# One attention tile fewer projected ahead of the attention slots, the other five spaced five slots apart

## The chip, the cores and the metric

The kernel runs on the 8 cores of one Trainium2 chip. Each core has its own engines: TensorE (PE in the profile, with PEld for its weight loads), VectorE (DVE), ScalarE (ACT), GpSimd (POOL) and SyncE (SP). The metric is the device time of the slowest core in microseconds (us), lower is better. Times inside the trace are us from the start of the core's span, core 0 unless another is named.

## The reference, cut to what matters

One layer of a hybrid encoder: a layer norm, one input projection, two mixers on the same rows (sliding-window attention and an RWKV-7 recurrence), an output projection, a norm, and a channel mixer. The change touches only the attention mixer:

```python
q, k, v = split_cols(p_att, ATT_SIZES)                 # 1024, 128, 128 columns
q = rope(q.reshape(B, T, ATT_HEADS, HEAD_DIM), pos)    # 16 heads of 64
k = rope(k.reshape(B, T, ATT_KV_HEADS, HEAD_DIM), pos) # 2 heads
# each 64-frame chunk of queries sees its own and the two chunks before it (192 keys)
s = jnp.einsum('bnqkgd,bnskd->bnkgqs', qc, kb) * ATT_SCALE
p = sink_softmax(s, sinks)                             # max, exp, sum with a learned sink
o = jnp.einsum('bnkgqs,bnskd->bnqkgd', p, vb)
```

The prompt has 4 streams of 2048 frames, the sample 8 streams of 32 frames.

## The kernel before, in words

A core walks 16 tiles of 128 frames of a prompt stream (`NT` = 2048 frames, four groups of 512) and one short sample tile, "s". Everything runs in stages that are closed on every engine: `end("mix")` and `begin("mix")` make each engine wait for all the others.

**The mix stage** is a table of 351 rounds, `ROUNDS`. Each round lists steps; every engine's program goes through the rounds and issues its own part of each step, so the table is the order of every engine's queue. It holds the input projections and the RWKV recurrence. Step Q is the norm of the recurrence's output (four parts, lines 1806 to 1814 on DVE; the last of them multiplies by a gate that PE forms from `lor` and `lg` in the bank `pPS`). Steps A, from round 319 on, project attention tiles ahead of time: those in `NEARLY`, by `att_steps`.

**Projecting a tile** is one step "kv" (16 matmuls of 256 columns, keys and values) and four steps "q" (each 8 matmuls of 512 columns, half of the contraction for half of the heads). I call each of these five a *piece*. The read of a piece is: DVE multiplies keys, or a finished half of the queries, by the rotary table (`att_turned`, lines 1851 and 1852, `ropeA`, `ropeB`), ScalarE copies the values (line 1366, `vt_seq`), and GpSimd combines (lines 2223 and 2224, `ktb`, `qtok`). Then steps "kt" and "qt" turn (transpose) the result on PE, and ScalarE or DVE copies it to `kT_seq` or `qT` (lines 1372, 1377, 1857). Tile 11 is the last of `NEARLY`. Its rows of the input are `h2c`; tiles 12 to 15 read `hT`.

**The attention stage** is a second table, `ASLOTS`, of 39 slots, for 36 units (a chunk of queries and one group of 8 heads). Unit x has its scores "sc" in its slot, its softmax normalisation "nr" in the next, the turn "tr" of its probabilities in the one after, and its product with the values "pv" in the fourth. On PE a slot is: scores (`pVB` or `pIP`), a piece if the slot has one (`pPS`), two turns of `Pn` (`pR` and `pVA`), values (`pVC`), and then "kt" or "qt", if due. On ScalarE it is: the exponentials of the unit just scored (line 1420), the value copy of a "kv", the copy `PT` of the first turn (line 1429), and the copy to `MA` (line 1442). On DVE: the row maximum (line 1898) and two small operations, the rotary products, the copy `PT` of the second turn (line 1918).

**PSUM banks.** In the mix stage the pieces alternate between two banks (ring `IP`) and kt and qt between the two banks of ring `TT`. In the attention stage all pieces share the one bank `pPS` (ring `PJ`), and kt and qt take the next of the two banks `pR` and `pVA` that the turns use too (ring `RT`):

```python
def att_ring(t):
    return RINGS["IP"] if t in NEARLY else RINGS["PJ"]
def turn_ring(t):
    return RINGS["TT"] if t in NEARLY else RINGS["RT"]
```

In the words that follow, slot n is slot n of `ASLOTS`. Before the change, tile 12 has kv and its first query piece in slot 2, three more query pieces in slots 3 to 5, kt in slot 4 and qt in slots 6 and 8; tiles 13, 14 and 15 do the same 6, 12 and 18 slots later.

Of the kernel before, what the change touches and what calls it, by code (L numbers as in the profile page):

```python
# [198 lines left out]


ATILES = [6, 7, "s"] + list(range(8, 16))
NEARLY = ATILES[0:7]
A_AT = BASE[3] + 80


def att_steps():

    out, order = {}, []
    for t in NEARLY:
        order += [("kv", t, 0)] + ([("q", t, i) for i in range(4)] if t != 6 else [])  # L210
# [104 lines left out]
def att_slots():  # L315


    slots = {}

    def put(i, item):  # L320
        slots.setdefault(i, []).append(item)
    start = {t: 2 + 6 * n for n, t in enumerate(ATILES[len(NEARLY):])}
    place = {}
    for x in AUNITS:
        place[x] = max(len(place), start.get(x[0], -7) + 7)
    end = max(place.values()) + 4
    for i in range(end):
        for x, p in place.items():
            if i == p:
                put(i, ("sc", x))  # L330
        for x, p in place.items():
            if i == p + 1:
                put(i, ("nr", x))
        for t, s0 in start.items():
            if i == s0:
                put(i, ("kv", t))
            if s0 <= i < s0 + 4:
                put(i, ("q", t, i - s0))
        for x, p in place.items():
            if i == p + 2:  # L340
                put(i, ("tr", x))
        for x, p in place.items():
            if i == p + 3:
                put(i, ("pv", x))
        for t, s0 in start.items():
            if i == s0 + 2:
                put(i, ("kt", t))
            if i == s0 + 4:
                put(i, ("qt", t, 0))
            if i == s0 + 6:  # L350
                put(i, ("qt", t, 1))
    return [slots.get(i, []) for i in range(end)]


ASLOTS = att_slots()


# [25 lines left out]
def build(table):  # L383
# [325 lines left out]
# [6 lines that stand above are left out]
# [1890 lines left out]
```

## Time and profile before

| | |
|---|---|
| median of 3 runs | 2584.96 us (2555.23 to 2762.41) |
| the profiled execution, its own time | 2551.14 us |
| its span, core 0 (the slowest) | 2549.6 us |
| PE busy | 2129.4 us, 84% of the span |
| DVE, ACT, POOL busy | 54%, 43%, 23% |
| granted TensorE clock, core 0 | 0.912 of full |

The span is the time from the first to the last instruction of a core; the profiled execution's own time is 1.5 us more. A share of busy time is an average over all stages and says little of one of them; the stage that the change touches ends at 1398.40 us and begins, on the attention side, at 1225.40 us.

### The profile page before, as it was taken

To read this page: it belongs to the slowest core of one execution; us is meant where nothing else is said; L and a number is where in the kernel's file an instruction comes from. 1 tells how busy PE (TensorE), PEld (TensorE's weight loads), DVE (VectorE), ACT (ScalarE), POOL (GpSimd) and SP (SyncE) were. 2 spreads that over 40 slices of the span, in tenths; PEclk is the share of its full clock that TensorE was granted. 3 is DMA by queue.
4 is the path that set the end of the run, shared out by engine and by line. 5 is a ranking of instruction groups with operands and counts; after the bars stand their busy time and mean duration, and the time that the engine had idled before them with its cause. 6 is when DMAs were issued, how large, how long until landed. Compare 5 with 4: busy or idle time off the path is not lost.

```text
span 2549.6 us, 59609 instructions; the slowest of 8 cores (2530.2 to 2549.6 us)
## 1 busy us (share of the span) xinstructions
PE 2129.4 (84%) x23004; PEld 1274.4 (50%) x23196; DVE 1370.5 (54%) x2958; ACT 1085.5 (43%) x2119; POOL 585.5 (23%) x696
## 2 busy tenths in 40 slices
PE   1767777678787788888788986999999999999994
PEld 0334444445444344444344444666666666666662
DVE  2556566545565455644455348666631166665457
ACT  2666576555654455532356126333310033333124
POOL 0333234323332333322243330100001000001000
PEclk9888799878898888989785998999999999999997
DMA  5332344333432224240001432644334544444644
GB/s 126 84 76 44 73 88 93 68 84 68 84 60 43 51 52 78 42 113 1 12 11 26 67 56 48 108 73 71 65 63 75 95 75 72 73 73 66 105 84 144
DMA packets 62134, 177.90 MB, mean 70 GB/s; under 512 B 11968, under 2 KB 20832, under 8 KB 58880
## 3 DMA queue, kind: packets, MB, share of 16 engines
q0 software_dynamic: 41088, 139.15, 32.8%
q1 hardware_dynamic: 20768, 34.93, 4.1%
q8 instruction: 188, 3.08, 0.5%
q14 instruction: 90, 0.74, 0.1%
HBM read 300.40 MB, written 12.79 MB: 123 GB/s over the span
## 4 chain that ended last, share of the span: by engine, by line
PE 67%; DVE 12%; ACT 10%; issue 8%; DMA 2%; POOL 1%; DVEq 0%; ACTq 0%; SPq 0%; POOLq 0%
PE pIP L752 22%; PE pVB L752 10%; PE pPS L752 8%; PE pVA L752 6%; PE pVC L752 5%; PE pR L752 5%; PE pVA L753 3%; PE pVB L753 3%; PE pVC L753 2%; DVE WT L1765 2%; PE pR L753 1%; ACT WT L1313 1%; DMA S_s<-swkv_in 1%; ACT P L1420 1%; ACT VT L1318 1%
## 5 line engine op out<-in xcount | busy, mean ns | idle before, releaser
L752 PE MATMUL pIP<-hT,wsl 128*128 128x512 bf16 (+2 forms) x1675 | 371.3, 362 | 42.6 <-issue 18.6
L752 PEld LDWEIGHTS pIP<-hT,wsl 128*128 128x128 bf16 x1840 | 147.3, 103 | 208.0 <-issue 111.1
L752 PE MATMUL pIP<-h1T,wsl 128*128 128x354 bf16 (+1 forms) x1056 | 167.6, 317 | 20.6 <-ACT h1T L1486 20.6
L2139 POOL DMA_DIRECT2D wsl<-w_up x88 | 46.5, 531 | 550.1 <-PE pIP L752 188.9
L1765 DVE TENSOR_TENSOR WT<-pVB,WT 128x512 bf16<-128x512 f32 (+1 forms) x131 | 89.2, 681 | 148.8 <-PE pVB L753 135.6
L752 PE MATMUL pVB<-h1T,wsl 128*128 128x354 bf16 (+1 forms) x1056 | 165.7, 314 | 2.9 <-DVE acc L2034 2.9
L752 PEld LDWEIGHTS pIP<-h1T,wsl 128*128 128x128 bf16 x1056 | 103.2, 98 | 80.2 <-issue 21.5
L753 PE MATMUL pVA<-Lk,WT 64*64 64x64 bf16 (+1 forms) x2624 | 75.7, 199 | 80.9 <-ACT WT L1313 78.3
L752 PEld LDWEIGHTS pVB<-h1T,wsl 128*128 128x128 bf16 x1056 | 102.6, 97 | 60.8 <-issue 3.2
L753 PEld LDWEIGHTS pVA<-Lk,WT 64*64 64x64 bf16 (+1 forms) x2624 | 58.9, 112 | 141.8 <-issue 141.7
L2125 POOL DMA_DIRECT2D wsl<-w_rw x98 | 57.4, 588 | 269.4 <-PE pIP L752 186.7
L1310 ACT CAST Lk<-pVA 128x512 bf16<-128x512 f32 (+1 forms) x164 | 94.8, 578 | 53.1 <-PE pVA L753 52.3
L753 PE MATMUL pVB<-WT,Lk 64*64 64x128 bf16 (+2 forms) x3152 | 111.6, 214 | 2.9 <-DVE W L1742 1.2
L1313 ACT CAST WT<-pVB 128x512 bf16<-128x512 f32 (+1 forms) x131 | 76.2, 582 | 87.2 <-DVE WT L1765 80.6
L2143 POOL DMA_DIRECT2D wsl<-w_dn x64 | 34.2, 539 | 340.4 <-PE pVB L752 104.1
L2206 POOL TENSOR_TENSOR S_p<-St,PC 128x256 f32<-128x256 f32 x64 | 53.0, 829 | 254.8 <-DVE St L1796 219.4
L1505 ACT ACTIVATE acc<-pVA,cvb,cvw 128x352 f32<-128x352 f32 (+1 forms) x33 | 21.3, 645 | 202.8 <-PE pVA L752 178.6
L753 PEld LDWEIGHTS pVB<-WT,Lk 64*64 64x64 bf16 (+1 forms) x3152 | 88.7, 116 | 22.8 <-issue 22.5
L752 PE MATMUL pIP<-cb,xnb 128*128 128x128 bf16 (+1 forms) x272 | 34.1, 288 | 78.8 <-ACT xnb L1219 55.5
L752 PE MATMUL pVA<-h1T,wsl 128*128 128x354 bf16 (+1 forms) x528 | 84.7, 312 | 1.4 <-DVE acc L2034 1.4
L752 PE MATMUL pPS<-h1T,wsl 128*128 128x354 bf16 (+1 forms) x528 | 84.7, 312 | 0.0
L752 PE MATMUL pR<-h1T,wsl 128*128 128x354 bf16 (+1 forms) x528 | 84.7, 312 | 0.0
(535 smaller groups left out, 4913.5 us busy)
## 6 DMA issues: line engine op xcount, KB each, us to landing
wsl<-w_rw POOLq DMA_DIRECT2D x98, 512.0 KB, 5.5
wsl<-w_up POOLq DMA_DIRECT2D x88, 512.0 KB, 6.2
wsl<-w_dn POOLq DMA_DIRECT2D x64, 352.0 KB, 5.8
xt<-xseq SPq DMA_DIRECT2D x16, 1024.0 KB, 5.2
wsl<-w_out POOLq DMA_DIRECT2D x16, 512.0 KB, 6.1
wab<-w_att POOLq DMA_DIRECT2D x5, 1024.0 KB, 13.1
h1T<-w_dn POOLq DMA_DIRECT2D x12, 352.0 KB, 17.9
y_main<-RB SPq DMA_DIRECT2D x8, 352.0 KB, 2.3
```

The source lines that it names most:

```text
L752: return pe.matmul(out, lhsT, rhs, start=start, stop=stop)
L753: return pe.matmul(out, lhsT, rhs, start=start, stop=stop, tile_position=pos)
L1310: act.copy(Lk[k % 2][:, :, 0:C], c3(VA.at(("A", k) + K)[:, 0:512], NCH)[:, :, 0:C]).then_inc(*s.inc("act_done", ("L", k) + K, ("rd", ("A", ...
L1313: act.copy(WT[k % 2][:, :, 0, 0:C], c3(VB.at(("B", k) + K)[:, :], NCH)[:, :, 0:C]).then_inc(*s.inc("act_done", ("W", k) + K, ("rd", ("B", ...
L1318: act.copy(VTu[:, :, x, :], c3(VC.at(("tr", x) + K)[:, :], NCH)).then_inc(*s.inc("act_done", ("rd", ("tr", x) + K), *([("VTd",) + K] if x ...
L1420: act.activation(pf[:, i, 0:nk], pb[:, i * 256:i * 256 + nk], AF.Exp, bias=st["nm"][:, i:i + 1], scale=ATT_SCALE, accum_out=st["den"][:, i ...
L1505: act.activation(acc[:, 0:n], pb[:, 2:2 + n], AF.Identity, bias=cvb[:, ft:ft + 1], scale=cvw[:, ft, 2:3]).then_inc(*s.inc("act_done", ("cv ...
L1765: dve.tensor_tensor(dst, c3(VB.at(("B", k) + K)[:, :], NCH)[:, :, 64:64 + C], WT[(k - 1) % 2][:, :, 1, 0:C], ALU.add).then_inc(*s.inc("dve ...
L2125: pool.dma_start(out=wsl[q % NWB][:], in_=w_rw[tile_of(nm, u)]).then_inc(*s.inc("w_slot%d" % (q % NWB), ("wrw", q), by=16))
L2139: pool.dma_start(out=wsl[slot][:], in_=w_up[x[1]]).then_inc(*s.inc("w_slot%d" % slot, ("ld",) + x, by=16))
L2143: pool.dma_start(out=dst, in_=src).then_inc(*s.inc("w_slot%d" % slot if slot < NSLOT else "w_keep%d" % (slot - NSLOT), ("ld",) + x, by=16))
L2206: pool.tensor_tensor(st, St[:, 0:w_, :], b3(pc_, 64), ALU.mult).then_inc(*s.inc("pool_done", ("S32",) + K))
```

## The change

Tile 11 leaves `NEARLY`, so it is projected in the attention slots. The five tiles 11 to 15 start at slots 0, 5, 10, 15 and 20 (it was four tiles at 2, 8, 14 and 20). Their kv piece stands alone in the first slot, and the four query pieces in the four slots behind it; qt follows one slot later than before relative to the start, kt is where it was. There are still 39 slots, and each unit is in the same slot as before.

```diff
 ATILES = [6, 7, "s"] + list(range(8, 16))
-NEARLY = ATILES[0:7]
+NEARLY = ATILES[0:6]
...
-    start = {t: 2 + 6 * n for n, t in enumerate(ATILES[len(NEARLY):])}
+    start = {t: 5 * n for n, t in enumerate(ATILES[len(NEARLY):])}
...
-        place[x] = max(len(place), start.get(x[0], -7) + 7)
+        place[x] = max(len(place), start.get(x[0], -8) + 8)
...
-            if s0 <= i < s0 + 4:
-                put(i, ("q", t, i - s0))
+            if s0 < i <= s0 + 4:
+                put(i, ("q", t, i - s0 - 1))
...
             if i == s0 + 2:
                 put(i, ("kt", t))
-            if i == s0 + 4:
+            if i == s0 + 5:
                 put(i, ("qt", t, 0))
-            if i == s0 + 6:
+            if i == s0 + 7:
                 put(i, ("qt", t, 1))
```

What this does to the queues is seen best on PE. First the end of the mix stage and the first slots, before (`pIP<-wab,h2c` are pieces, `pVB<-cb,qtok` and `pVB<-cb,ktb` are qt and kt, `pVB<-kT_seq,qT` the scores of slot 0):

```order
L752 MATMUL pIP<-wab,h2c 128x512 x8
L752 MATMUL pIP<-wab,h2c 128x256 x16
L752 MATMUL pPS<-lor,lg 128x512
L752 MATMUL pPS<-lor,lgb 128x512
L752 MATMUL pVB<-cb,qtok 128x128 x4
L752 MATMUL pIP<-wab,h2c 128x512 x8
L752 MATMUL pVB<-cb,ktb 128x128
L752 MATMUL pIP<-wab,h2c 128x512 x16
L752 MATMUL pVB<-cb,qtok 128x128 x4
L752 MATMUL pIP<-wab,h2c 128x512 x8
L752 MATMUL pVB<-cb,qtok 128x128 x4
L753 MATMUL pVB<-kT_seq,qT 128x192 x4
```

The same place of PE's queue with the change:

```order
L752 MATMUL pIP<-wab,h2c 128x512 x8
L752 MATMUL pPS<-lor,lg 128x512
L752 MATMUL pPS<-lor,lgb 128x512
L752 MATMUL pVB<-cb,qtok 128x128 x4
L753 MATMUL pVB<-kT_seq,qT 128x192 x4
L752 MATMUL pPS<-wab,h2c 128x256 x16
L753 MATMUL pIP<-kT_seq,qT 128x192 x4
L752 MATMUL pPS<-wab,h2c 128x512 x8
L753 MATMUL pVB<-kT_s,qT_s 128x160 x2
L752 MATMUL pPS<-wab,h2c 128x512 x8
L752 MATMUL pR<-cb,Pn 128x128 x4
L753 MATMUL pVA<-cb,Pn 64x128 x4
```

The five pieces of tile 11 (48 matmuls), its kt and its two qt have left the place between the last query piece of tile 10 and the first scores, and kv and the first query piece of a tile are no longer neighbours. In ScalarE's queue, at the first two slots, stands before:

```order
L1420 ACTIVATE P,den<-pVB,nm 128x192 x4
L1422 ACTIVATE es<-ts 128x4
L1420 ACTIVATE P,den<-pIP,nm 128x192 x4
L1422 ACTIVATE es<-ts 128x4
L1420 ACTIVATE P,den<-pVB,nm 128x160 x2
```

and with the change:

```order
L1420 ACTIVATE P,den<-pVB,nm 128x192 x4
L1422 ACTIVATE es<-ts 128x4
L1366 CAST vt_seq<-pPS 128x128
L1420 ACTIVATE P,den<-pIP,nm 128x192 x4
L1422 ACTIVATE es<-ts 128x4
```

The value copy of tile 11, which frees the bank `pPS` for its first query piece, now stands between the exponentials of units 0 and 1.

## Rows read from the trace of the kernel before

**Rows 1.** The page: the chain that ended last, by engine.

```profile
PE 67%; DVE 12%; ACT 10%; issue 8%; DMA 2%; POOL 1%; DVEq 0%; ACTq 0%; SPq 0%; POOLq 0%
```

**Rows 2.** Busy time by stretch: start:end, length, each engine's busy us, PEclk, DMA.

```profile
1207.48:1225.40 17.92, 12.07 (x63) 6.05 (x64) 5.76 (x10) 1.12 (x3) 4.56 (x8) 0.90 0.00 1
...
1225.40:1353.35 127.95, 104.30 (x616) 55.22 (x617) 68.62 (x178) 65.85 (x278) 48.51 (x51) 0.78 0.08 16
```

**Rows 3.** Timeline, end of the mix stage: start, us, engine, instruction, idle before it.

```profile
1207.48 2.86 PE L752 MATMUL pIP<-wab,h2c 128*128 128x256 bf16 x16 [2.21 <-DVE rs L1806]
1207.62 0.73 POOL L2224 TENSOR_TENSOR qtok<-ropeA,ropeB 128x256 bf16<-128x256 f32 x1
...
1211.09 0.27 ACT L1366 CAST vt_seq<-pIP 128x128 bf16<-128x128 f32 x1 [5.83 <-DVE ropeB L1852]
...
1211.84 0.75 DVE L1814 SCALAR_TENSOR_TENSOR MR<-rs,vec,pPS 128x512 bf16<-128x512 f32 x1 [0.17 <-PE pVB L752]
...
1223.10 0.72 POOL L2224 TENSOR_TENSOR qtok<-ropeA,ropeB 128x256 bf16<-128x256 f32 x1
...
1224.08 0.38 PE L752 MATMUL pVB<-cb,qtok 128*128 128x128 bf16 x4 [3.32 <-POOL qtok L2224]
1224.57 0.69 DVE L1857 CAST qT<-pVB 128x512 bf16<-128x512 f32 x1 [2.34 <-PE pVB L752]
...
1225.40 0.32 PE L753 MATMUL pVB<-kT_seq,qT 64*128 64x192 bf16 x1 [0.94 <-DVE qT L1857]
...
1229.95 3.59 PE L752 MATMUL pPS<-wab,hT 128*128 128x256 bf16 x16
```

**Rows 4.** PE's waits in the attention stage: who for whom, us in total, times, longest.

```profile
PE pR L752 <- ACT PT L1429: 11.4, 10, 2.5
PE pVA L752 <- ACT PT L1429: 9.6, 7, 2.8
PE pPS L752 <- ACT vt_seq L1366: 4.7, 4, 1.3
PE pVB L753 <- ACT es L1422: 3.4, 1, 3.4
```

**Rows 5.** Timeline of slot 10, which ends with kt of tile 13.

```profile
1275.08 0.50 PE L753 MATMUL pVB<-kT_seq,qT 64*128 64x192 bf16 x4
...
1275.72 1.89 PE L752 MATMUL pPS<-wab,hT 128*128 128x512 bf16 x8
...
1279.40 0.59 ACT L1429 CAST PT<-pVA 128x512 bf16<-128x512 f32 x1
...
1280.14 0.22 PE L752 MATMUL pVA<-cb,ktb 128*128 128x128 bf16 x1 [1.19 <-ACT PT L1429]
```

**Rows 6.** Busy time by slot: 0 to 2, 3, 4, 5, then 21, 22, 23.

```profile
1225.40:1239.09 13.69, 9.24 (x43) 4.80 (x43) 5.19 (x15) 5.10 (x25) 3.53 (x4) 0.50 0.24 51
...
1239.09:1242.40 3.31, 3.31 (x25) 1.68 (x23) 2.80 (x8) 1.65 (x7) 0.72 (x1) 1.00 0.00 0
1242.40:1247.71 5.31, 4.56 (x27) 2.24 (x26) 2.88 (x8) 2.31 (x12) 2.13 (x3) 1.00 0.00 0
1247.71:1253.47 5.76, 5.76 (x26) 2.57 (x25) 2.46 (x7) 2.46 (x11) 1.47 (x1) 0.70 0.00 0
...
1332.19:1335.69 3.50, 3.50 (x27) 1.84 (x25) 3.02 (x8) 1.56 (x8) 0.65 (x1) 1.00 0.02 5
1335.69:1340.83 5.14, 3.88 (x26) 2.00 (x26) 3.37 (x8) 3.77 (x16) 4.18 (x5) 1.00 0.30 47
1340.83:1346.13 5.30, 5.30 (x26) 2.39 (x25) 2.74 (x7) 2.67 (x11) 1.47 (x1) 0.68 0.27 55
```

**Rows 7.** The same of slots 24 to 26, of 27 to 34, and of 35 to the end.

```profile
1346.13:1358.60 12.47, 8.41 (x58) 4.58 (x57) 7.39 (x20) 8.65 (x35) 5.80 (x5) 0.72 0.01 2
...
1358.60:1386.68 28.08, 24.39 (x129) 12.73 (x129) 18.50 (x49) 19.62 (x86) 11.75 (x9) 0.50 0.12 20
1386.68:1398.40 11.72, 8.98 (x45) 4.39 (x44) 4.01 (x10) 5.75 (x20) 3.98 (x4) 0.50 0.27 45
```

## The prediction, made before the changed kernel ran

> **What bounds the kernel now.** I read the page's chain of waits first: PE holds 67% of the chain that ended last, DVE and ACT 22% together, issue 8% [rows 1]. So PE is the limit where it is full, and elsewhere the end is set by waits that PE has for others. The change touches two neighbouring stretches, so I read those by stretch, and not the whole span.
>
> The first is the end of the mix stage. From the kv piece of tile 11 at 1207.48 to the first scores at 1225.40 there are 17.92 us, and PE is busy in 12.07 of them, DVE in 5.76, POOL in 4.56 [rows 2]. Almost all of it is tile 11. The reader is to see the last link: PE's last turn started at 1224.08 after waiting 3.32 us for POOL's `qtok`, DVE's copy to `qT` at 1224.57 followed, and the scores could start only then [rows 3]. Nothing lies beside this: the stage is closed on all engines.
>
> The second is the attention stage, 1225.40 to 1398.40 (173.0 us). Slots 0 to 25 take 127.95 us at a mean granted clock of 0.78 of full [rows 2]; from slot 27 on there is no piece and the clock is 0.50 throughout [rows 7]. Three kinds of slot are to be told apart. (a) A piece and no kt or qt: PE is busy in all of its 3.31 or 3.50 us at full clock, and in all of 5.76 or 5.30 us when the granted clock fell in it to about 0.7 [rows 6]. There are eight such slots (3, 5, 9, 11, 15, 17, 21, 23), six between 3.31 and 3.61 and two low, mean 4.01. (b) A piece and kt or qt: 5.31, and in slot 22 5.14, with PE busy 4.56 and 3.88 [rows 6]; there are four (4, 10, 16, 22), mean 5.12. (c) kv and a query piece together, in slots 2, 8, 14 and 20, with two pieces of PE's work and a wait between them.
>
> Why (b) is long is shown by slot 10: the scores start at 1275.08, ScalarE comes to the copy `PT` at 1279.40 behind four exponentials, and only then is a bank free for kt, at 1280.14, 5.06 us after the slot began [rows 5]. PE paid 21.0 us of such waits for `PT` in 17 places [rows 4]. That length is a chain of DVE and ACT, and PE's piece of 1.89 us [rows 5] lies inside of it for nothing.
>
> **What is removed.** The five pieces of tile 11, its kt and two qt leave the mix stage. What then is last there? PE's piece of tile 10 is over before 1207.48, POOL's `qtok` of tile 10 ends at 1207.62 + 0.73 = 1208.35, and PE needs 0.26 to start on such a release (for tile 11, POOL's `qtok` ended at 1223.10 + 0.72 = 1223.82 and PE's turn started at 1224.08). From the start of the last turn to the first scores are 1225.40 - 1224.08 = 1.32 us [rows 3]. So the scores start at 1208.35 + 0.26 + 1.32 = 1209.9, which is **15.5 us earlier**. The other candidate is the last norm of the recurrence: its final operation ran at 1211.84 [rows 3], behind the rotary products of tile 11 in DVE's queue and behind a gate that PE formed after the kv piece. Both go. If it kept its time, it would end at 1212.59 and the scores start near 1212.7, a saving of 12.7. I take 15.5, since everything that this operation needs besides stood ready before tile 11's kv.
>
> **What is added.** The five pieces of tile 11, 5 slots for a tile instead of 6, so slots 0 to 24 have exactly one piece each, 25 pieces where there were 20. The cost is worked out by the kinds of slot. kt and qt fall in slots 2, 5, 7, 10, 12, 15, 17, 20, 22, 25, 27: eleven slots, where four tiles had twelve (4, 6, and so on to 26), because qt of one tile and kt of the next share slots 7, 12, 17 and 22. And kind (c) is gone.
> - Slots 3 to 24: 14 of kind (a) at 4.01 = 56.1; 8 of kind (b) at 5.12 = 41.0.
> - In 5, 10, 15 and 20 the value copy of kv, 0.27 us [rows 3], stands ahead of `PT` on ScalarE; in 7, 12, 17 and 22 PE turns twice, some 0.2 us. Together 2.0.
> - Slots 0 to 2: 13.69 before at half clock with two pieces [rows 6]. A third at half clock is 3.59 [rows 3], but PE stood 3.4 us before the scores of slot 2 [rows 4], and the piece lies there now. Between 13.9 (all of the wait filled) and 17.3 (none). The value copy of tile 11 is between the exponentials of units 0 and 1, and DVE's maximum of unit 1 behind its rotary products, so not all is hidden: I take 15.0.
> - Slots 25, 26, 27: one with qt, one with nothing, one with qt. Slots 24 to 26 were that pattern, 12.47 [rows 7]; slot 25 alone may start at a lower clock, so 12.9.
> - Slots 28 to 34: 7 x 28.08 / 8 = 24.6; from 35 to the end 11.7 [rows 7].
>
> Sum: 56.1 + 41.0 + 2.0 + 15.0 + 12.9 + 24.6 + 11.7 = 163.3 us against 173.0, so the attention stage gets **9.7 us shorter** although it does more. Where the gain comes from: 4.7 us of waits for `vt_seq` [rows 4] lay between kv and the query piece behind it in the same slot. Now a slot lies between, and in it the scores; and the slots that had no piece (6, 7, 12, 13, 18, 19) and let PE idle carry one.
>
> DMA: no transfer moves. The rows of tiles 8 to 11 were loaded before tile 8, and the output weights are still asked for in slots 13, 21, 29 and 37. Later stages wait for nothing else that moved, so the 25.2 us come through to the end.
>
> **The uncertain term is the clock.** The mean 4.01 holds two slots of eight at a lower clock. Each came right behind a slot of kind (b), where PE had waited; the other two slots of kind (b) were followed by full clock. Now kind (b) comes every 2 or 3 slots. If every slot of kind (a) were full, at 3.51, the stage would save another 7.0, the start 1.1 and the doubled slots 2.0: 10.1 us. A rule of the Trainium skill speaks against this change. The page "TensorE: Matmul & The Clock Gate", section "A second HAM failure mode: psum-queue depth-cycling", says that where matmul groups cycle through PSUM banks and TensorE idles a little between them again and again, the clock swings between its levels and throughput falls. By that rule the pieces of tile 11, moved from two banks to the one bank `pPS`, would be a loss and the result the slower rival below. Slots 5 and 23 agree with it, slots 11 and 17 do not.
>
> **The rivals.**
> 1. *The pieces are not hidden.* Slots 0 to 25 took 127.95, and 26 slots without a piece take 26 x 3.51 = 91.3, so each of four tiles cost 36.7 / 4 = 9.2 us [rows 2, 7]. A fifth at that price makes the stage 182.2, and the net is -15.5 + 9.2 = -6.3: 2544.8. For it: PE is full in kind (a). Against it: the waits for `PT` are there to be filled. Price exact if the waits per piece stay.
> 2. *Slower: the clock stays at half through the slots.* Place: slots 3 to 24. Kind (a) then costs the mean of 5.76 and 5.30, 5.53, and kind (b) twice the 3.88 us of PE's work, 7.8 [rows 6]. 14 x 5.53 + 8 x 7.8 + 15.0 + 12.9 + 24.6 + 11.7 = 204.0, which is +31.0, net +15.5: 2566.6. It decides from the point where it eats 25.2 us, at 2.0 to 2.7 for a slot: some 11 of the 22 slots more at the low level than now. For it: the clock was 0.50 in slots 0 to 2 and from slot 27. Against it: those are stretches with idle PE, and slots 0 to 24 will be fuller than before.
> 3. *All full:* 25.2 + 10.1 = 35.3 less, 2515.8.
> 4. *It doesn't do what it says:* the stage end is held by the recurrence's last norm, and only 12.7 us go there. 2528.7, hard to tell from the forecast, so no case of its own.
>
> **How the numbers follow.** The profiled execution took 2551.14 us. With 25.2 less it takes 2525.9. The median of the three runs, 2584.96, lies 33.8 above the profile and the lowest, 2555.23, 4.1 above. The same for the changed kernel gives 2530 to 2560; I name 2530. Chances: forecast 0.60, rival 1 0.20, rival 2 0.08, rival 3 0.12. The range reaches from 2508 (below rival 3, for a start of the stage that I have wrong by some us) to 2578 (rival 2 with some us of a run's spread, and the forecast or rival 1 with 33.8 of it). About 2% is what a measurement of this kernel can tell from no change, 51 us here. No case reaches that from the profiled time; against the median of the three runs the forecast would be 2.1% less, so I give faster by over 2% 0.22, within 2% 0.75, slower by over 2% 0.03.
>
> **What the profile of the changed kernel would show.** The first scores some 15.5 us earlier than 1225.40, right after one wait of PE for `qtok`. Slots 5, 10, 15, 20 and the other slots of kt and qt at 5.1 to 5.6 us, the rest between at 3.5 or, where the clock is low, 5.5; no wait for `vt_seq` but one in slot 1. An attention stage of 163 us. I am wrong if most slots of kind (a) are over 5 us (rival 2), or if kind (b) slots grow by the length of their piece, which would mean that the piece was on the path (rival 1).

## The result: 1.0% faster, and the profile after

| | before | after |
|---|---|---|
| median of all runs | 2553.76 us (11 runs) | 2562.66 us (11 runs) |
| ratio | 1 | 0.9896, 95% interval 0.9878 to 0.9913 |
| median span of cores 4 to 7 in the profiled execution | 2541.8 us | 2511.4 us |
| first piece of tile 6 to the first scores, core 0 | 99.3 us | 84.3 us |
| first scores to the first matmul of the output projection, core 0 | 173.6 us | 156.3 us |
| from there to the end, core 0 | 1150.6 us | 1151.7 us |

The medians of all runs are no measure here, since 6 of the 11 runs of the changed kernel were disturbed (2562.66 to 2733.93 us, with a lower granted clock on some cores), and the ratio leaves those out. It is 26.6 us of 2553.76 (22 to 31).

The profiled execution took 2536.09 us, and its core 0 is late before the changed code begins: its first 1142 us hold 873.90 us of busy PE at a granted clock of 0.84, where before had 820.75 us at 0.88 in 1126 us. Cores 4 to 7 of that execution show no such thing. So whole spans of cores 0 to 3 are not compared, but stretches are: each of the first two stretches of the table agrees on all eight cores within 0.5 us, in both kernels. The last one lies between 1150.6 and 1151.7 us before and at 1151.7 to 1152.0 after, but for cores 2 and 3, at 1172.

```profile
0.00:1142.00 1142.00, 873.90 (x14502) 493.64 (x14502) 609.62 (x1329) 638.58 (x1082) 360.46 (x393) 0.84 0.36 72
```

The same stretch of before, by the same columns (length, busy PE, PEld, DVE, ACT, POOL, clock, DMA):

```profile
0.00:1126.00 1126.00, 820.75 (x14326) 480.23 (x14502) 609.41 (x1329) 636.34 (x1082) 360.65 (x393) 0.88 0.37 73
```

**The end of the mix stage**, timeline of the changed kernel, answers to [rows 3]:

```profile
1223.42 0.77 DVE L1811 SCALAR_TENSOR_TENSOR rs<-rs,vec,bon 128x512 f32<-128x512 f32 x1
1223.60 1.17 POOL L2224 TENSOR_TENSOR qtok<-ropeA,ropeB 128x256 bf16<-128x256 f32 x1
1224.36 0.75 DVE L1814 SCALAR_TENSOR_TENSOR MR<-rs,vec,pPS 128x512 bf16<-128x512 f32 x1 [0.17 <-DVE rs L1811]
1224.92 0.58 PE L752 MATMUL pVB<-cb,qtok 128*128 128x128 bf16 x4 [3.13 <-POOL qtok L2224]
1225.61 0.69 DVE L1857 CAST qT<-pVB 128x512 bf16<-128x512 f32 x1 [0.50 <-PE pVB L752]
...
1226.44 0.79 PE L753 MATMUL pVB<-kT_seq,qT 64*128 64x192 bf16 x4 [0.94 <-DVE qT L1857]
```

The links are those that were forecast: POOL's `qtok` of tile 10, PE's turn, DVE's copy, scores. The recurrence's last norm (line 1814) ended at 1225.11, 0.50 us before the copy started. Counted from the first piece of tile 6 it started 3.4 us earlier than before (82.3 us behind it, where it was 85.7), so it did not keep its time, as was forecast. The stage part is 99.26 - 84.33 = 14.9 us shorter (forecast 15.5); POOL's operation took 1.17 us here instead of 0.73, and from the start of the turn to the scores it was 1.52 us instead of 1.32.

**The slots**, busy time by slot: 0 to 2 together, 3, 5, 6, 7, 10, 11, 12, 21, then 25 to 27 and 28 to 34 together. They answer to [rows 6, 7]:

```profile
1226.44:1237.01 10.57, 9.56 (x51) 5.22 (x51) 5.63 (x17) 5.44 (x25) 3.32 (x4) 0.78 0.31 66
...
1237.01:1240.42 3.41, 3.37 (x24) 1.69 (x23) 2.55 (x8) 1.70 (x7) 2.35 (x4) 1.00 0.02 5
...
1244.76:1250.41 5.65, 4.54 (x37) 3.16 (x37) 3.07 (x10) 3.15 (x17) 3.42 (x6) 1.00 0.00 0
1250.41:1256.19 5.78, 5.78 (x31) 2.73 (x29) 1.97 (x6) 2.99 (x11) 1.50 (x2) 0.70 0.00 0
1256.19:1261.83 5.64, 4.80 (x35) 2.60 (x34) 3.73 (x9) 2.83 (x12) 2.10 (x2) 1.00 0.00 0
...
1268.84:1274.50 5.66, 4.06 (x37) 2.93 (x37) 3.95 (x11) 3.77 (x17) 4.39 (x6) 1.00 0.00 0
1274.50:1279.74 5.24, 5.24 (x26) 2.46 (x25) 2.18 (x6) 2.99 (x11) 1.47 (x1) 0.67 0.01 3
1279.74:1284.56 4.82, 3.98 (x30) 2.17 (x30) 3.62 (x9) 2.94 (x12) 2.13 (x3) 1.00 0.00 0
...
1317.39:1320.89 3.50, 3.50 (x27) 1.84 (x25) 2.07 (x6) 2.11 (x9) 0.88 (x2) 1.00 0.14 40
...
1332.80:1346.89 14.09, 9.27 (x57) 5.05 (x57) 7.59 (x20) 9.32 (x39) 6.42 (x6) 0.64 0.01 2
1346.89:1370.82 23.93, 21.11 (x113) 11.10 (x113) 16.05 (x43) 16.20 (x71) 9.44 (x8) 0.50 0.13 23
```

The three kinds are there: full slots at 3.4 to 3.6 us (4.34 in slot 4, whose scores have a mask), slots 6 and 11 at 5.78 and 5.24 where the clock fell, slots with kt or qt at 4.8 to 5.7. But slots 0 to 2 take 10.57 us and their mean clock is 0.78, not 0.50. PE's waits in the stage answer to [rows 4]:

```profile
PE pVA L752 <- ACT PT L1429: 11.0, 11, 2.6
PE pR L752 <- ACT PT L1429: 6.6, 7, 1.3
PE pVB L753 <- DVE qT L1857: 0.9, 1, 0.9
...
PE pPS L752 <- ACT vt_seq L1366: 0.5, 1, 0.5
```

The wait of 3.4 us in front of the scores of slot 2 is gone, that for `vt_seq` fell from 4.7 to 0.5, and the waits for `PT` fell from 21.0 to 17.6.

### The profile page after: what moved, and what is told of

Same layout as the page of the kernel before. It is cut to its first block, busy times and chain, and to the rows that moved or that the text cites. A ratio compares the mean times of both kernels' runs of the same rounds, so it can differ in the third digit from the quotient of the medians.

```text
span 2534.5 us, 59796 instructions; the slowest of 8 cores (2502.6 to 2534.5 us)
## 1 busy us (share of the span) xinstructions
PE 2167.3 (86%) x23196; PEld 1281.9 (51%) x23196; DVE 1370.6 (54%) x2958; ACT 1086.9 (43%) x2119; POOL 585.5 (23%) x696
## 4 chain that ended last, share of the span: by engine, by line
PE 70%; DVE 10%; ACT 9%; issue 6%; DMA 2%; POOL 1%; DVEq 0%; ACTq 0%; SPq 0%; POOLq 0%
PE pIP L752 23%; PE pVB L752 10%; PE pPS L752 9%; PE pVA L752 6%; PE pVC L752 5%; PE pR L752 5%; PE pVB L753 4%; PE pVA L753 3%; PE pR L753 2%; PE pVC L753 2%; DVE WT L1765 1%; ACT WT L1313 1%; DMA S_s<-swkv_in 1%; DMA wsl<-w_rw 1%; ACT P L1420 1%
## 5 line engine op out<-in xcount | busy, mean ns | idle before, releaser
L752 PE MATMUL pIP<-hT,wsl 128*128 128x512 bf16 (+2 forms) x1840 | 422.9, 377 | 22.8 <-DMA wsl<-w_rw 12.6
L752 PE MATMUL pVC<-h1T,wsl 128*128 128x354 bf16 (+1 forms) x528 | 84.7, 312 | 0.0
```

The source lines that it names most:

```text
L752: return pe.matmul(out, lhsT, rhs, start=start, stop=stop)
```

## The experiments

Each was held to two numbers of core 0 beside its ratio: the mix part and the attention part, as in the table above. The mix part is the same on all eight cores within 0.1 us in every kernel. The attention part is not, so the lowest and the highest of the eight cores stand beside core 0.

| kernel | mix part | attention part | all cores | ratio to before (95%) |
|---|---|---|---|---|
| before | 99.3 | 173.6 | 173.1 to 173.6 | 1 |
| changed kernel | 84.3 | 156.3 | 156.3 to 156.7 | 0.9896 (0.9878 to 0.9913) |
| the same again | 84.3 | 156.3 | 156.2 to 156.8 | 0.9900 (0.9878 to 0.9923) |
| fewer ahead only | 84.4 | 181.3 | 177.9 to 181.7 | 0.9975 (0.9955 to 0.9995) |
| layout only | 99.3 | 160.3 | 156.1 to 160.3 | 0.9942 (0.9922 to 0.9963) |
| kt apart | 84.3 | 161.7 | 161.2 to 165.0 | 0.9898 (0.9878 to 0.9918) |
| before, empty slots filled | 99.2 | 169.9 | 169.4 to 170.5 | 0.9988 (0.9973 to 1.0002) |
| all starts one later | 84.3 | 152.8 | 152.8 to 153.4 | one run |
| five ahead | 72.6 | 169.6 | 164.8 to 172.2 | 0.9872 (0.9855 to 0.9888) |
| five ahead, packed | 72.6 | 166.9 | 160.7 to 167.0 | 0.9869 (0.9833 to 0.9906) |
| copy first | 84.3 | 150.3 | 148.2 to 150.3 | 0.9844 (0.9821 to 0.9867) |
| five ahead packed, copy first | 72.6 | 159.3 | 156.5 to 159.3 | 0.9836 (0.9793 to 0.9879) |
| copy first, kt apart | 84.3 | 145.5 | 145.1 to 145.9 | 0.9832 (0.9815 to 0.9850) |
| copy first, kt apart, one later | 84.3 | 143.0 | 143.0 to 143.4 | none |

### One part alone: fewer ahead

```diff
-NEARLY = ATILES[0:7]
+NEARLY = ATILES[0:6]
-    start = {t: 2 + 6 * n for n, t in enumerate(ATILES[len(NEARLY):])}
+    start = {t: 6 * n for n, t in enumerate(ATILES[len(NEARLY):])}
```

> One part alone: tile 11 leaves the tiles projected ahead, but the layout in the slots stays as before (kv and the first query piece in one slot, six slots for a tile, starts 0, 6, 12, 18, 24). Theory (the gain in the attention stage comes from the layout): the mix stage ends about 15 us earlier, and the attention stage gets no shorter than the 173.0 us of before, 173 to 177, since there are again 15 slots with kt or qt and a wait for vt_seq in each tile; in all some 13 us faster than before. Rival (the layout is worth nothing, it is only that the pieces of tile 11 fill waits): the attention stage is near the 156.5 us of the changed kernel, in all 30 us faster.

The mix part is 14.9 us shorter and the attention part 7.7 us longer (4.6 to 8.1 by core): the fifth tile was paid for, close to the 9.2 us of the prediction's first rival. The theory held in its direction, since the gain in the attention part is not there without the layout, and missed in size: the stage is over its 173 to 177, and the whole is 6.4 us faster by the ratio (1 to 11), not 13. The rival of this run did not hold. PE's wait for the value copy is there again, and slots 1 and 2, behind a slot 0 with two pieces, run at full clock:

```profile
PE pPS L752 <- ACT vt_seq L1366: 5.9, 5, 1.3
...
1208.48:1210.74 2.26, 2.26 (x13) 0.96 (x13) 1.39 (x4) 0.32 (x2) 0.00 (x0) 1.00 0.00 0
1210.74:1215.43 4.69, 2.91 (x20) 1.47 (x19) 3.73 (x9) 3.03 (x15) 3.79 (x4) 1.00 0.00 0
```

### The other part alone: the layout

```diff
# the changed kernel with
-NEARLY = ATILES[0:6]
+NEARLY = ATILES[0:7]
-    start = {t: 5 * n for n, t in enumerate(ATILES[len(NEARLY):])}
+    start = {t: 2 + 6 * n for n, t in enumerate(ATILES[len(NEARLY):])}
```

> The other part alone: seven tiles are still projected ahead, four tiles in the slots, six slots apart as before (starts 2, 8, 14, 20), but kv stands alone in its slot and the queries behind it. Theory: the mix stage is unchanged; in the attention stage the waits for vt_seq (4.7 us) go and one or two low stretches of the clock with them, so 164 to 168 us instead of 173.0; in all 5 to 9 us faster. Rival (kv ahead is worth nothing by itself, the gain is from having no slot without a piece): 172 to 174 us.

The attention part is 13.3 us shorter than before (17.3 on core 1), more than the theory's 5 to 9. Slots 2 to 7 hold the same work in both kernels: the five pieces of tile 12, its kt and its first qt. Before, and in this kernel:

```profile
1229.59:1263.26 33.67, 29.04 (x149) 14.68 (x149) 15.43 (x44) 13.58 (x61) 10.71 (x12) 0.70 0.01 3
1231.04:1259.17 28.13, 24.92 (x149) 13.72 (x150) 15.80 (x44) 14.66 (x68) 12.14 (x13) 0.86 0.02 4
```

They are 5.5 us shorter, and PE is busy 4.1 us less for the same matmuls, at a mean clock of 0.86 instead of 0.70. The waits for `vt_seq`, 4.7 us before, are gone from the stage, while those for ScalarE's `PT` stand at 21.8 (21.0 before). With slots 7, 13 and 19 without a piece, as slots 0 and 1, four tiles in this layout take 160.3 us, and the five tiles of the changed kernel 156.3. So there the fifth tile costs nothing (-4.0 us on core 0; from -4.0 to +0.3 by core).

### Slots with kt or qt

```diff
-            if i == s0 + 2:
+            if i == s0 + 3:
                 put(i, ("kt", t))
```

> The changed kernel with kt one slot later (three behind kv's slot), so that it no longer shares a slot with the second qt of the tile before: 15 slots with kt or qt instead of 11. Theory (each such slot is a chain of DVE and ACT some 1.5 us longer than PE's work): the attention stage grows by 4 x 1.5 = 6 us, from 156.5 to 161 to 164. Rival (PE's work sets all slots, and turns only move the wait): under 1.5 us of growth.

5.3 us more in the attention part for four more such slots, 1.3 us each, near the theory's 1.5: the price of a slot of kind (b) over kind (a) is confirmed. Six other cores have 4.6 to 5.1, and core 6 has 8.7, since two more of its slots fell to the low clock. The whole kernel's ratio, 0.9898, does not resolve it.

### Does the idle time cost through the clock?

```diff
+        def filler(i):
+            pb, free = RINGS["PJ"].take(("fill", i))
+            for w in s.need("pe", *free): pe.wait_ge(*w)
+            for kc in range(8):
+                r_ = mm(pb[:, :].rearrange("p (b n) -> p b n", b=2), h2c[:, kc, 0:128], wab[:, 1:3, kc, :], kc == 0, kc == 7)
+            r_.then_inc(*s.inc("pe_done", ("rd", ("fill", i))))
...
                 elif what == "sc":
                     att_scores(*x)
+                    if i in (0, 1, 6, 7, 12, 13, 18, 19):
+                        filler(i)
```

> The kernel before, and nothing moved, but in the eight slots without a piece (0, 1, 6, 7, 12, 13, 18, 19) PE also computes a piece that nobody reads, 8 matmuls of 512 columns right behind the scores. Theory (idle slots let the granted clock fall, and the kv slot behind them pays for it): slots 2, 8, 14 and 20, which took 9.5, 8.3, 10.5 and 9.1 us, fall to 6.5 to 8, and the attention stage gets shorter in spite of the added work, 160 to 170 us instead of 173.0. Rival (the clock in these slots has other causes, added work is added time): 8 x 1.8 us or more are added, less the 3.4 us wait in slot 1, so 180 us or more.

64 more matmuls, whose results nobody reads, and the attention part is 3.7 us shorter (2.8 to 3.9 by core). Busy time of slots 0, 1, 2, then 8, 14 and 20:

```profile
1225.62:1229.51 3.89, 3.89 (x12) 1.33 (x13) 1.28 (x3) 1.76 (x9) 0.00 (x0) 0.56 0.71 149
1229.51:1231.78 2.27, 2.27 (x14) 0.98 (x13) 1.39 (x4) 0.38 (x3) 0.00 (x0) 1.00 0.18 45
1231.78:1237.58 5.80, 4.54 (x35) 2.85 (x35) 2.38 (x8) 2.88 (x16) 3.49 (x4) 1.00 0.02 3
...
1261.76:1271.10 9.34, 7.32 (x45) 4.15 (x45) 2.63 (x9) 3.10 (x13) 2.02 (x3) 0.82 0.00 1
...
1293.33:1300.92 7.59, 5.85 (x45) 3.62 (x45) 2.94 (x9) 3.77 (x17) 3.21 (x5) 1.00 0.40 69
...
1322.00:1329.65 7.65, 5.74 (x45) 3.56 (x45) 2.83 (x9) 3.83 (x18) 2.86 (x5) 1.00 0.06 18
```

Slots 2, 8, 14 and 20 of the kernel before:

```profile
1229.59:1239.09 9.50, 8.40 (x35) 4.31 (x35) 2.64 (x9) 3.15 (x16) 3.53 (x4) 0.51 0.04 10
...
1263.26:1271.57 8.31, 7.15 (x45) 4.26 (x45) 2.94 (x9) 4.70 (x21) 3.53 (x4) 0.82 0.00 1
1291.83:1302.34 10.51, 9.35 (x46) 4.92 (x45) 3.36 (x9) 4.80 (x21) 4.06 (x5) 0.59 0.29 50
1323.12:1332.19 9.07, 7.74 (x46) 4.49 (x45) 3.04 (x9) 4.76 (x22) 3.71 (x5) 0.75 0.05 15
```

Where the granted clock was raised, the slot got cheaper: slot 2 from 9.50 at 0.51 to 5.80 at 1.00 (slots 0 and 1 together grew from 4.19 to 6.16, so slots 0 to 2 fell from 13.69 to 11.96), slot 14 from 10.51 at 0.59 to 7.59 at 1.00, slot 20 from 9.07 at 0.75 to 7.65 at 1.00. In slot 8 the clock stayed at 0.82, and it got dearer by 1.0, against the expectation. The rival, work is time, is refuted for the stage. The whole kernel's ratio, 0.9988, does not exclude no change.

### Where the first piece lies

```diff
-    start = {t: 5 * n for n, t in enumerate(ATILES[len(NEARLY):])}
+    start = {t: 1 + 5 * n for n, t in enumerate(ATILES[len(NEARLY):])}
```

> The changed kernel with its five tiles one slot later (starts 1, 6, 11, 16, 21), so that slot 0 has no piece. Theory (the slots 0 to 2 are cheap in the changed kernel because a piece in slot 0 fills PE's wait for the first softmax and lifts the granted clock): slots 0 to 2 take 1 to 3 us more for one piece less, where the piece itself would make them 2 us shorter. Rival (they are cheap because kv and a query piece no longer share a slot at half clock, and where the first piece lies matters little): slots 0 to 2 take less or the same, 8.5 to 10.6 us, and the attention stage is within 2 us of 156.5.

Busy time of slots 0 and 1 together, 2, then 7 and 8, which hold the pieces that slots 6 and 7 hold in the changed kernel:

```profile
1212.46:1216.75 4.29, 4.29 (x24) 2.72 (x25) 2.67 (x7) 2.06 (x11) 0.00 (x0) 0.50 0.67 142
1216.75:1220.88 4.13, 2.83 (x19) 1.39 (x19) 2.16 (x9) 2.74 (x16) 3.45 (x4) 0.93 0.09 22
...
1238.63:1242.98 4.35, 4.35 (x30) 2.30 (x28) 2.17 (x6) 2.10 (x9) 0.81 (x1) 1.00 0.01 4
1242.98:1247.80 4.82, 3.98 (x30) 2.18 (x30) 3.63 (x9) 3.60 (x16) 2.78 (x4) 1.00 0.01 2
```

The theory fell: without a piece in slot 0 the first three slots take 8.42 us, 2.15 less than in the changed kernel, about what the missing piece (1.89 us at full clock) and the missing kt are worth. The first piece can lie in slot 0 or 1; the clock is up by slot 2 in both. The rival is right on that and missed the rest: the stage was 3.5 us shorter, more than its 2. Slots 7 and 8 took 9.17 here, at full clock, and their likes in the changed kernel 11.42, with a granted clock of 0.70 in the first; one slot is low here, slot 22, where the changed kernel has two. Which slot the fall hits moves with the schedule, and I could not say beforehand which.

### A sixth tile in the slots

```diff
-NEARLY = ATILES[0:6]
+NEARLY = ATILES[0:5]
```

> One step further: five tiles ahead, six tiles in the slots five apart (starts 0 to 25), so the tiles 10 and 11 are both projected there. Theory: slots 25 to 29 get pieces at little cost (they ran at half clock without), the stage grows by 2 to 5 us from 156.5, while the mix stage loses another 8 to 15 us, less than for tile 11 because the last norms of the recurrence stand there and now become what ends the stage; in all 5 to 12 us faster than the changed kernel. Rival (the sixth tile is paid in full, 9.2 us in the slots, and the norms need their time anyway): within 3 us of the changed kernel or slower.

The mix part fell by 11.7, as expected, and there the recurrence's last norm is what ends the stage now (it was the fourth rival of the prediction, one tile later):

```profile
1197.62 0.75 DVE L1814 SCALAR_TENSOR_TENSOR MR<-rs,vec,pPS 128x512 bf16<-128x512 f32 x1 [0.17 <-DVE rs L1811]
...
1198.52 0.80 PE L753 MATMUL pVB<-kT_seq,qT 64*128 64x192 bf16 x4 [2.87 <-DVE MR L1814]
```

But the attention part grew by 13.3 instead of 2 to 5: nothing is left over on this core, and the rival is nearer. By core it grew by 8.2 to 15.8. The ratio, 0.9872, lies beside that of the changed kernel with overlapping intervals. The second try packed the last tile so that no slot has two scores:

```diff
-    start = {t: 5 * n for n, t in enumerate(ATILES[len(NEARLY):])}
+    start = {t: min(5 * n, 24) for n, t in enumerate(ATILES[len(NEARLY):])}
```

> Five tiles ahead and six in the slots, but tile 15 starts in slot 24 instead of 25, so that its units stand in their old slots, one in each, and the two scores in one slot at 33 are gone. Theory (five ahead lost at the end of the stage what it gained in the mix stage): the attention stage falls from 169.6 to 160 to 164, the mix stage stays as with five ahead; in all 5 to 9 us faster than five ahead, 8 to 12 faster than the changed kernel. Rival (the length came from the sixth tile's pieces): under 2 us less.

It won 2.7 us of the attention part, where the theory had a fall to 160 to 164 us and the rival one of under 2, so neither held on core 0; core 7 alone came to 160.7. Slot 24, with two pieces, took 7.02 us, and slot 31, with the last qt, 6.26.

### ScalarE's order

What is left in the changed kernel is the wait for `PT`. This edit changes no work, only the place of one copy in ScalarE's queue:

```diff
         for now in ASLOTS:
-            for what, *x in now:
+            for what, *x in sorted(now, key=lambda item: item[0] != "tr"):
```

> The changed kernel with one order turned on ScalarE: in each slot it copies the first turn of the probabilities ahead of the exponentials of the unit just scored, instead of behind them. Theory (slots with kt or qt last 4.8 to 5.7 us only because the bank for kt or qt is freed by that copy, which stands behind four exponentials): these slots fall to 3.6 to 4.3, PE's wait for the copy, 17.6 us, falls below 6, and the attention stage from 156.5 to 143 to 149; in all 7 to 13 us faster than the changed kernel. Rival (the exponentials then come later and the next units' softmax becomes the wait; nothing is won): 153 us or more.

The attention part went to 150.3 us, 6.0 less than in the changed kernel (6.0 to 8.5 less by core, 148.2 on core 5). Slots 5, 10, 11, 12 and 15 by busy time, and PE's waits:

```profile
1222.12:1226.60 4.48, 4.48 (x38) 3.15 (x37) 3.06 (x10) 2.26 (x13) 2.24 (x4) 1.00 0.00 0
...
1243.38:1247.65 4.27, 4.01 (x37) 2.91 (x37) 3.89 (x11) 3.00 (x16) 3.19 (x4) 1.00 0.00 0
1247.65:1252.13 4.48, 3.67 (x27) 1.92 (x25) 2.23 (x7) 2.90 (x14) 2.67 (x4) 1.00 0.02 4
1252.13:1256.94 4.81, 4.04 (x30) 2.15 (x29) 3.88 (x10) 3.76 (x19) 2.12 (x3) 1.00 0.00 0
...
1264.06:1268.02 3.96, 3.96 (x37) 2.91 (x37) 3.40 (x10) 2.89 (x15) 3.08 (x4) 1.00 0.41 82
```

```profile
PE pVA L752 <- POOL Pn L2259: 4.2, 6, 1.4
PE pPS L752 <- ACT vt_seq L1366: 3.2, 4, 1.1
PE pVA L752 <- DVE PT L1918: 1.4, 2, 0.8
...
PE pR L752 <- DVE PT L1918: 1.3, 2, 0.8
...
PE pR L752 <- ACT PT L1429: 0.5, 1, 0.5
```

The waits for ScalarE's `PT` fell from 17.6 us to 0.5, and waits for `Pn` (4.2), `vt_seq` (3.2, from 0.5) and DVE's copy (2.7) came in their place. Slots with a lone qt took 5.0 to 5.7 and take 3.9 to 4.5 now. Slot 12, with two turns, stayed at 4.81 and waits for DVE's copy, and slot 11, right behind a kv, waits 0.8 us for `vt_seq`. The theory held in its mechanism; the slots with two turns did not fall to its 3.6 to 4.3, and the attention part is 1.3 us over its range on core 0 and inside on core 5. Together with six tiles in the slots:

> Five tiles ahead with tile 15 at slot 24, and ScalarE's copy of the first turn ahead of the exponentials: both edits together. Theory: they add, since one takes time out of the mix stage and the other out of the waits in the slots; 2495 to 2508 us of profiled span, 1.8 to 2.4% faster than before. Rival (both feed on the same idle time of PE): no better than the better of the two alone.

The ratio is 0.9836, beside the 0.9844 of the copy alone, with overlapping intervals: as far as the runs tell, the rival is right, they hardly add. With kt apart, the same edit as above:

> ScalarE's copy of the first turn ahead of the exponentials, and kt one slot later so that it no longer shares a slot with a qt. With the copy behind the exponentials kt apart cost 5 us. Theory (with the copy first, a lone kt or qt waits for nothing, and what is left in slots 7, 12, 17 and 22, 4.7 to 5.5 us, is the wait of the second of two for DVE's copy): now kt apart wins 2 to 4 us, the attention stage falls from 148 to 150 to 145 to 147. Rival (what is left there is PE's work and the softmax): the stage grows by 1 to 5 us as before.

145.5 us, 4.7 less (2.6 to 4.7 by core, most where slot 21 had fallen to the low clock with the copy first): kt apart, which cost 5.3 us in the changed kernel, wins where the copy comes first. The theory's 145 to 147 held. The 2.7 us of waits for DVE's `PT` are gone from PE's list, and slot 12 is 3.84 us now:

```profile
1255.71:1259.55 3.84, 3.84 (x30) 2.07 (x29) 2.94 (x9) 2.79 (x13) 1.14 (x1) 1.00 0.00 0
```

In the same runs the changed kernel, run again, stood at 0.9900:

> The changed kernel once more, beside the two below on one chip, so that they can be set against it and against before in the same runs. Both theories: 1% faster than before (0.988 to 0.991), attention stage 156 to 157 us.

The last kernel has all three edits:

> ScalarE's copy of the first turn first, kt apart, and the five tiles one slot later (starts 1 to 21). Theory (a later start spared the changed kernel 3.5 us because fewer slots fell to the low clock): where the copy already stands first few slots are low, so only the start is left to win, and the attention stage goes from 145.5 to 143 to 145.5. Rival (the 3.5 us are there in any case): 142 or less.

Its attention part, 143.0 us, is the shortest and at the edge of the theory's range; the later start won 2.5 us here (1.9 to 2.6 by core) instead of 3.5. Its profiled execution took 2508.08 us, and it has no ratio. The fastest version with one is copy first with kt apart, 1.7% faster than before (1.5 to 1.85%), though its interval overlaps those of the two versions with the copy first above it.

## Why the prediction was right, and where it missed

**The removal** was right in its links and size: 15.5 forecast, 14.9 measured, and the bound of 12.7, with the last norm at its old time, did not come.

**The addition** was right in sign and short in size. Forecast 163.3 us on the span from 1225.40 to 1398.40 (173.0), measured 1226.44 to 1382.52, 156.1. Term by term:

| term | forecast | measured |
|---|---|---|
| slots 0 to 2 | 15.0 | 10.57 |
| slots 3 to 24, kind (a) | 56.1 | 54.2 |
| slots 3 to 24, kind (b) | 41.0 + 2.0 | 41.6 |
| slots 25 to 27 | 12.9 | 14.09 |
| slots 28 to 34 | 24.6 | 23.93 |
| 35 to the end | 11.7 | 11.70 |

The term that was mis-sized most is the first: 10.57 for 15.0. I took the 13.69 us that these slots needed before and added a third piece at half clock. But 9.50 of the 13.69 were slot 2, with PE busy in 8.40 of them at the low level, and that level was not to be taken over: in the changed kernel slot 0 is at 0.50 and slots 1 and 2 are at 0.95 and 1.00. The filled kernel shows that work in slots 0 and 1 is enough for it (slot 2 at 5.80 and clock 1.00, the pair still together), and fewer ahead alone shows it with real pieces. With the layout alone, where slots 0 and 1 have no piece, slot 2 is at 0.50 (0.60 on core 5), so splitting the pair is not what raised the clock there. How soon it rises is not given by the order of the slots alone: with five ahead the same slots 0 to 2 took 12.5 us, and slot 1 was at 0.50 on seven of the eight cores. The sentence of the prediction that PE's wait is filled was right, and the half clock beside it did not go with it: a wait that is filled is also idle time that no longer lowers the clock. The other terms are off by 1.9 and 1.4 us (kinds (a) and (b), too long), 1.2 (slots 25 to 27, too short) and 0.7.

**The clock in slots 3 to 24**: forecast 3.5 low slots of 14, by the mean of before; found 2 (slots 6 and 11). The Trainium skill ("TensorE: Matmul & The Clock Gate", section "A second HAM failure mode: psum-queue depth-cycling") describes a kernel in which small gaps between matmul groups, which cycle through banks, let the clock swing and cost throughput. The filled kernel agrees as far as gaps go, since with less idle time slots 2, 14 and 20 were faster; on the cycling through banks no run here decides. For this change the rival that was drawn from it, a loss, did not come: PE was busy in 141.43 of 173.00 us of the stage before and in 136.49 of 156.08 after. So idle time fell by 12.0 us, and busy time fell by 4.9 although five pieces were added, some 9.5 us at the 1.89 us of one piece at full clock (an estimate from [rows 5]); the mean clock rose from 0.71 to 0.82.

**The rivals.** The first, a tile paid in full, is what fewer ahead alone does (4.6 to 8.1 us); the layout is what voids it. The slow rival did not come. The third, all slots at full clock, had a stage of 153.2 us, and the measured 156.1 is nearer to it than to the forecast's 163.3. Its account is not what happened, though: of its 7.0 us in kind (a) 1.9 came, and of its 1.1 us in the start 4.4.

**The total.** 14.9 us from the mix part and 17.3 from the attention part, less 1.1 given back afterwards, make 31.1 us on core 0 and 30.4 in the median of cores 4 to 7. The forecast of 25.2 lies nearer to the ratio's 26.6 (22 to 31) than these do, and that is luck: the attention stage gained 16.9 us where 9.7 were forecast. The difference of some 4 us between the profiled stretches and the ratio is within its interval, at its edge, and stays open. The named 2530 us was for the median of all runs; that was 2562.66, inside the stated 2508 to 2578, and says as little of the change as the table of the result tells.

## What to carry to other kernels

Count an edit's slots by what ends each of them, full engine or chain, and price added work only in the full ones; a tile that cost 4.6 to 8.1 us in one order of steps cost nothing in another. When a change fills a wait, take the clock of the filled stretch, not that of the idle one. And look in every engine's queue for a short copy that frees a bank but stands behind long work: moving one copy ahead of four exponentials was worth 6.0 to 8.5 us of stage time without touching any work.

## What the runs showed that I had not expected

- Useless matmuls can pay for themselves: 64 of them made the attention part 3.7 us shorter, since PE's granted clock fell in fewer of the slots behind them (slots 2, 14 and 20 at 1.00, where they were at 0.51, 0.59 and 0.75). The whole kernel's ratio does not show it.
- The same edit, kt one slot later, cost 5.3 us and won 4.7 us on core 0, by whether ScalarE's copy stands behind the exponentials or ahead of them, where DVE's copy is then the one that PE waits for.
- Shifting all starts by one slot gave 3.5 us, in part by the clock of a few slots. Which ones it hits was the same on all cores with the shift (slot 22) and on seven of eight in the changed kernel (slots 6 and 11; on core 2, slots 6 and 21). In other versions it differed from core to core and the attention part with it, by 7.4 us at most (five ahead). I found no way to tell it from the order.
